# Second block of a hybrid model: state-space inputs and outputs in pieces, a later matrix load, biases on ScalarE

## What was changed

The input step becomes two pieces and the output step four, each a step of the list that the scheduler can place between parts of tiles. The second round's matrix load is placed behind the second round's uin instead of behind tile 4 (OPEN), and its wait on the queue is gone, as the queue issues it after that uin. The first input piece also comes behind the products of tile 5 (OPEN + 1). The bias additions of ua, za, ub, zb, gb and ga go from VectorE (tensor_scalar) to ScalarE (activation with Identity). The scheduler's durations of the pieces are set to match.

```diff
--- before.py
+++ after.py
@@ -226,7 +226,7 @@
             + [f"{s}{c}" for c in range(SG) for s in ("cre", "cim", "gre", "gim", "kmm", "kcopy", "matsout")])
 Z_DMA = ("bcin", "tabsout", "zeroout", "matsout")
 
-S_STAGES = ["input", "turn", "turned", "scan", "back", "state", "output", "copyy"]
+S_STAGES = ["input0", "input1", "turn", "turned", "scan", "back", "state"] + [f"output{l}" for l in range(PER)] + ["copyy"]
 IN_STAGES = ["uout", "ulanded", "uin", "landed"]
 OUT_STAGES = ["yout", "ylanded", "yin", "landed", "skip", "gelu"]
 OUT_DMA = ("yout", "ylanded", "yin", "landed")
@@ -365,8 +365,8 @@
                ("Z", "pow"): 2.0, ("Z", "oct"): 1.6, ("Z", "maps"): 1.8, ("Z", "decay"): 1.2, ("Z", "cre"): 4.0, ("Z", "cim"): 4.8,
                ("Z", "gre"): 4.2, ("Z", "gim"): 4.2, ("Z", "bcin"): 5.0, ("Z", "tabsout"): 8.0, ("Z", "zeroout"): 7.0, ("Z", "matsout"): 7.0,
                ("Z", "kmm"): 4.0, ("Z", "kcopy"): 2.1,
-               ("S", "input"): 2.4, ("S", "turn"): 1.8, ("S", "turned"): 1.0, ("S", "scan"): 1.8, ("S", "back"): 2.0,
-               ("S", "state"): 1.0, ("S", "output"): 4.0, ("SU", "uout"): 0.4, ("SU", "ulanded"): 4.5, ("SU", "uin"): 3.8,
+               ("S", "input"): 0.7, ("S", "turn"): 1.8, ("S", "turned"): 1.0, ("S", "scan"): 1.8, ("S", "back"): 2.0,
+               ("S", "state"): 1.0, ("S", "output"): 1.15, ("SU", "uout"): 0.4, ("SU", "ulanded"): 4.5, ("SU", "uin"): 3.8,
                ("SU", "landed"): 2.2, ("SY", "yout"): 0.4, ("SY", "ylanded"): 3.5, ("SY", "yin"): 3.8, ("SY", "landed"): 2.2}
     return special.get((kind, name), LENGTH[engine_of(e)])
 
@@ -586,7 +586,7 @@
         if kind == "load" and j > AHEAD:
             out = [("split_low", j - RAW, None)]
         if kind == "mats":
-            out = [("N", 0, "adds"), ("mm", OPEN, PARTS - 1), ("S", j - 2, "output")][min(j, 2):][:1]
+            out = [("N", 0, "adds"), ("SU", 1, "uin"), ("S", j - 2, S_STAGES[-2])][min(j, 2):][:1]
         if kind == "split_high":
             out = ([("load", j, None)] if j >= AHEAD else []) + [("mm", previous(S_SLOT, j), PARTS - 1)]
         if kind == "split_low":
@@ -620,15 +620,17 @@
             if j == ("ua", 0):
                 out.append(("mm", 1, PARTS - 1))
             if j == ("gb", 0):
-                out.append(("S", 2, "output"))
+                out.append(("S", 2, S_STAGES[-2]))
         if kind == "SU":
             if s == "uout":
                 out.append(e_last(("ua", j)))
             if s == "uin" and j >= 2:
-                out.append(("S", j - 2, "output"))
+                out.append(("S", j - 2, S_STAGES[-2]))
         if kind == "S":
-            if s == "input":
+            if s == "input0":
                 out += [("SU", j, "landed"), ("mats", j, None)]
+                if j == 0:
+                    out.append(("mm", OPEN + 1, PARTS - 1))
             if s == "copyy" and j >= 2:
                 out.append(("SY", j - 2, "ylanded"))
         if kind == "SY":
@@ -652,6 +654,8 @@
     kind, j, s = e
     if kind == "E" and s == "low":
         return "pool" if j[0] == "ub" else "vector"
+    if kind == "E" and s == "bias":
+        return "act"
     return engine_of(e)
 
 
@@ -1940,10 +1944,8 @@
                             if j == 0:
                                 sp.wait_ge(earlier["mats_out"], MATS_BEFORE + MATS_EACH * SG)
                                 sp.wait_ge(x_ready, KT)
-                            elif j == 1:
-                                sp.wait_ge(tile_done, outputs_to(OPEN))
-                            else:
-                                sp.wait_ge(state_stage, SS.before(j - 2, "output") + 1)
+                            elif j >= 2:
+                                sp.wait_ge(state_stage, SS.before(j - 2, S_STAGES[-2]) + 1)
                             last = MATS["lags"][0]
                             sp.dma_start(mats[j % 2][:, 0:last], matsD[j, :, 0:last]).then_inc(mats_in[j % 2], 16)
                             for d in range(SUB):
@@ -2022,10 +2024,14 @@
                             i, o = j[1], j[1] % 2
                             act.wait_ge(branch_stage[o], BA[o].before(j, s))
                             act.activation(OH[:, i, :], merged[o][:, :], ACT.Copy).then_inc(branch_stage[o], 1)
-                        elif kind == "E" and s in ("tanh", "high", "square"):
+                        elif kind == "E" and s in ("tanh", "high", "square", "bias"):
                             kd_, i = j
                             act.wait_ge(tile_stage, E2.before(j, s))
-                            if kd_ == "glu" and s == "tanh":
+                            dst = {"ua": u[:, i % SG, :], "za": za[:, i % SG, :], "ub": tmp[:, :], "zb": zb[i % SG][:, :],
+                                   "gb": acc[:, i, :], "ga": sga(i)}.get(kd_)
+                            if s == "bias":
+                                ins = act.activation(dst, dst, ACT.Identity, bias=p2("b_in", IN2[kd_] + i))
+                            elif kd_ == "glu" and s == "tanh":
                                 n = S_OUT_AT[j]
                                 act.wait_ge(tile_done, OUT_BASE + n + 1)
                                 ins = act.activation(tmp[:, :], ps[:, n % S_BANKS, :], ACT.Tanh, scale=0.5, bias=half_glu[:, i:i + 1])
@@ -2107,25 +2113,23 @@
                             kd_, i = j
                             n = S_OUT_AT[j]
                             b = ps[:, n % S_BANKS, :]
-                            if s in ("tanh", "high", "square") or (kd_ == "ub" and s == "low"):
+                            if s in ("tanh", "high", "square", "bias") or (kd_ == "ub" and s == "low"):
                                 continue
                             v.wait_ge(tile_stage, E2.before(j, s))
                             if j == ("ua", 0) and s == "scale":
                                 pre_vector(v, 1)
                             if s == e2_stages(j)[0]:
                                 v.wait_ge(tile_done, OUT_BASE + n + 1)
-                            if s in ("scale", "bias") and kd_ != "pw":
+                            if s == "scale" and kd_ != "pw":
                                 dst = {"ua": lambda: u[:, i, :], "za": lambda: za[:, i, :], "ub": lambda: tmp[:, :],
                                        "zb": lambda: zb[i][:, :], "gb": lambda: acc[:, i, :], "ga": lambda: sga(i)}[kd_]()
                                 if s == "scale" and j == ("gb", 0):
-                                    v.wait_ge(state_stage, SS.before(2, "output") + 1)
+                                    v.wait_ge(state_stage, SS.before(2, S_STAGES[-2]) + 1)
                                 if s == "scale" and kd_ == "ua":
                                     in_time = lambda ap: ap.rearrange("p (c s) -> p c s", s=SUB)
                                     ins = v.tensor_tensor(dst.rearrange("p (s c) -> p c s", c=NSUB), in_time(b), in_time(rstd[:, :]), ALU.mult)
-                                elif s == "scale":
+                                else:
                                     ins = v.tensor_tensor(dst, b, rstd[:, :], ALU.mult)
-                                else:
-                                    ins = v.tensor_scalar(dst, dst, p2("b_in", IN2[kd_] + i), None, ALU.add)
                             elif s == "silu" and kd_ != "glu":
                                 z = (za[:, i, :] if kd_ == "za" else zb[i][:, :])
                                 ins = v.scalar_tensor_tensor(out=z, in0=tmp[:, :], scalar=1.0, in1=z, op0=ALU.add, op1=ALU.mult)
@@ -2214,9 +2218,10 @@
                             products(pe, S_SLOT[j], part, ps[:, n % S_BANKS, :], rH, rL, depth, kt0=(s // each) * depth, parts=each)
                             if j == 0 and s == PARTS - 1:
                                 square_sums(pe, 0)
-                        elif kind == "S" and s in ("input", "output"):
+                        elif kind == "S" and s[:-1] in ("input", "output"):
                             pe.wait_ge(state_stage, SS.before(j, s))
-                            for n in range(2 * PER if s == "input" else 0):
+                            h = int(s[-1])
+                            for n in range(PER * h, PER * (h + 1)) if s[:-1] == "input" else ():
                                 l, e = n // 2, n % 2
                                 rows = slice(HD * e, HD * (e + 1))
                                 of_group = Us[j % 2][:, n * NSUB:(n + 1) * NSUB]
@@ -2226,7 +2231,7 @@
                                 for i, name in enumerate(("gre", "gim")):
                                     ins = pe.matmul(ps[rows, WBANK, i * half + l * NSUB:i * half + (l + 1) * NSUB],
                                                     mat(j, name)[:, l * P + HD * e:l * P + HD * (e + 1)], of_group, start=True, stop=True)
-                            for l in range(PER if s == "output" else 0):
+                            for l in (h,) if s[:-1] == "output" else ():
```

## The program it belongs to

```python
def second_block(x, ...):
    h = _rmsnorm(x, norm_g)
    proj = h @ w_in + b_in
    ua, za, ub, zb, ga, gb = jnp.split(proj, SPLITS, axis=-1)
    ya = _s5_branch(ua, ...) * jax.nn.silu(za)
    yb = _pool_branch(ub, pool_w, pool_scale) * jax.nn.silu(zb)
    merged = (jax.nn.sigmoid(ga) * (ya @ w_branch_a)
              + jax.nn.sigmoid(gb) * (yb @ w_branch_b))
    return _rmsnorm(x + merged @ w_out, final_norm_g)

def _s5_branch(u, ...):          # s_t = abar * s_(t-1) + bbar u_t, complex; y_t = Re(c s_t)
    bu_re, bu_im = (einsum('blgc,gpc->blgp', ug, b) for b in (bbar_re, bbar_im))
    _, _, s_re, s_im = lax.associative_scan(_complex_linear_combine, (a_re, a_im, bu_re, bu_im), axis=1)
    y = einsum('blgp,gcp->blgc', s_re, c_re) - einsum('blgp,gcp->blgc', s_im, c_im)
    y = jax.nn.gelu(y.reshape(bsz, seq, SSM_WIDTH) + d_skip * u)
    return y * jax.nn.sigmoid(y @ w_glu + b_glu)
```

## Baseline

| | |
|---|---|
| median of 3 runs | 2522.82 us (2521.14 to 2523.16) |
| profiled execution, its own time | 2522.34 us |
| its span | 2520.6 us |
| PE (TensorE matmul) busy | 2421.3 us, 96% |
| DVE (VectorE) busy | 1256.3 us, 50% |
| ACT (ScalarE) busy | 1057.5 us, 42% |
| POOL (GpSimd) busy | 1153.6 us, 46% |

### Its profile

The page is one execution under the profiler, slowest core; times in us unless marked ns, Lnnn a source line. Parts: engine busy times, 40 slices in busy tenths (PEclk is TensorE's granted clock), DMA queues, the critical chain, the costliest instruction groups (busy, mean ns, idle before and its releaser), DMA issues.

```text
span 2520.6 us, 35035 instructions
## 1 busy us (share of the span) xinstructions
PE 2421.3 (96%) x13972; PEld 1924.9 (76%) x13972; DVE 1256.3 (50%) x2172; ACT 1057.5 (42%) x2254; POOL 1153.6 (46%) x848
## 2 busy tenths in 40 slices
PE   7999999999999999988999999999999999799998
PEld 5777777777778888766878777787777788677886
DVE  4767654673341111266667446633485511566453
ACT  5565643543343323345566434443533332313342
POOL 4323323334666555543323233356665564433464
PEclk9999999999999999989999999999999999878999
DMA  4211112122223233311111122223234332362232
GB/s 138 67 51 51 51 43 68 59 76 76 92 76 100 92 94 99 101 59 51 58 44 60 43 68 67 68 84 110 66 111 122 121 98 93 99 185 85 93 99 75
DMA packets 76514, 207.47 MB, mean 82 GB/s; under 512 B 16704, under 2 KB 27712, under 8 KB 75840
## 3 DMA queue, kind: packets, MB, share of 16 engines
q1 hardware_dynamic: 76352, 205.24, 25.9%
HBM read 194.72 MB, written 10.49 MB: 81 GB/s over the span
## 4 chain that ended last, share of the span: by engine, by line
PE 81%; DVE 9%; ACT 4%; POOL 2%; issue 2%; DMA 1%; SPq 0%; DVEq 0%; ACTq 0%; POOLq 0%
PE ps L933 23%; PE ps L935 21%; PE ps L934 21%; PE ps L1855 2%; PE ps L1859 2%; PE ps L1908 1%; PE ps L1920 1%; PE ps L1836 1%; POOL wL L906 1%; ACT wH L899 1%; PE ps L1914 1%; ACT prob L1404 1%; DVE ctw L1143 1%; DVE ctmp L1143 1%; PE ps L1885 1%
## 5 line engine op out<-in xcount | busy, mean ns | idle before, releaser
L906 POOL TENSOR_TENSOR wL<-raw,wH 128x512 fp32r<-128x512 f32 x660 | 901.7, 1388 | 1143.7 <-ACT wH L899 1143.4
L899 ACT ACTIVATE wH<-raw 128x512 fp32r<-128x512 f32 x660 | 379.7, 624 | 769.5 <-PE ps L935 766.1
L933 PE MATMUL ps<-hH,wH 128*128 128x512 f32 x1592 | 667.5, 419 | 11.0 <-DVE tmp L1693 8.8
L935 PE MATMUL ps<-hH,wL 128*128 128x512 f32 x1592 | 633.4, 398 | 0.0
L934 PE MATMUL ps<-hL,wH 128*128 128x512 f32 x1592 | 631.2, 396 | 0.0
L933 PEld LDWEIGHTS ps<-hH,wH 128*128 128x128 f32 x1592 | 303.7, 191 | 82.8 <-issue 22.7
L935 PEld LDWEIGHTS ps<-hH,wL 128*128 128x128 f32 x1592 | 303.4, 191 | 67.8
L934 PEld LDWEIGHTS ps<-hL,wH 128*128 128x128 f32 x1592 | 304.9, 191 | 54.9 <-issue 0.7
L933 PE MATMUL ps<-OH,wH 128*128 128x512 f32 x576 | 230.8, 401 | 4.9 <-DVE acc L1722 1.8
L935 PE MATMUL ps<-OH,wL 128*128 128x512 f32 x576 | 227.8, 396 | 0.0
L934 PE MATMUL ps<-OL,wH 128*128 128x512 f32 x576 | 227.8, 395 | 0.0
(11 more groups left out here) (405 smaller groups left out, 3461.8 us busy)
## 6 DMA issues: line engine op xcount, KB each, us to landing
raw<-w SPq DMA_DIRECT2D x345, 512.0 KB, 3.5
mats<-matsD SPq DMA_DIRECT2D x4, 1408.0 KB, 6.6
x<-xT SPq DMA_DIRECT2D x8, 256.0 KB, 5.8
matsD<-Cd SPq DMA_DIRECT2D x8, 256.0 KB, 2.7
matsD<-wide SPq DMA_DIRECT2D x4, 512.0 KB, 3.6
mats<-lagsD SPq DMA_DIRECT2D x32, 64.0 KB, 6.4
outT<-acc SPq DMA_DIRECT2D x8, 256.0 KB, 2.2
matsD<-tab SPq DMA_DIRECT2D x8, 128.0 KB, 1.9
```

The lines of the kernel that those rows point to most:

```text
L899: act.activation(weights_at(slot)[0][:, k, :], raw[:, n % RAW, k, :], ACT.Copy).then_inc(high_done, 1)
L906: pool.tensor_tensor(low[:, k, :], raw[:, n % RAW, k, :], high[:, k, :].bitcast(F32), ALU.subtract).then_inc(low_done, 1)
L933: pe.matmul(out, wh, rH[:, t, :], start=(t == 0), stop=False)
L935: mm = pe.matmul(out, wl, rH[:, t, :], start=False, stop=(t == depth - 1))
```

## Forecast, written ahead of the run

TensorE was taken to bound the kernel. Gains of 8 (input wait), 4 (states) and 9 (clock) sum to 21 us, less some 3 us of exchanges: 18 to 19 us, so 2504 us, range 2493 to 2515 us.

## Measured

The kernel needs nearly the same time, 0.3% less.

The changed kernel takes 2516.68 us (median of 9 runs) against 2522.82 us; the ratio is 0.997, with a 95% interval of 0.9958 to 0.9982. It is faster, by about 6 us, a third of the 19 us forecast, and 2516.68 us lies just above the range. One of its nine runs stood at 6539.74 us and is left out of the ratio; the median is hardly moved by it.

The account below looks back on a forecast made before the run.

Parts of the forecast that it names:

- The clock: Output pieces: half clock and slow products behind each block cost about 14 us; pieces between products regain 9.
- The wait for the first inputs: Before group 0's inputs: u goes out some 5 us sooner, tile 5's products run ahead; 7 to 8 of 8.0 us go.
- The waits for VectorE's states: Before the outputs: with biases off VectorE and outputs in pieces, 4 of the 7.4 us go.
- Biases on ScalarE: Each bias is one more exchange between VectorE and ScalarE, which also splits weights: some 3 us come back.
- What TensorE gains: After the second block's groups: the gain should last to the end, since TensorE is nearly always busy afterwards.
- One reading of the prediction: Second block: TensorE is idle or at a low clock only around the state-space groups.

## Afterwards

### Why the prediction was right in direction and wrong in size

The change made the kernel 6 us faster, not 19. The main cause: TensorE still stood still for 2.5 and 2.1 us, waiting for VectorE's states, right ahead of the output pieces of groups 1 and 2; behind each wait the granted clock went to 1.2 GHz for 14 and 17 us, and the pieces, now spread among full products, put those at half speed too. With nothing altered but the order, so that more full products stand ahead of the outputs, the kernel took 2500.1 us, 16.6 us less, TensorE was busy for 14.5 us less with the same products, and the low clock between 2200 and 2300 us shrank from 37 to 7 us. The second cause is a wait of 5.8 us ahead of the first input products, which was forecast to go nearly whole and stayed.

- The clock. The prediction put its cost at 14 us and had the pieces give back 9 of them. This is the step that failed. The size of the cost was about right (36 us of work at the low level, up to 18 us), but the same 36 us of work ran there afterwards. The prediction took the small products as the sole cause; the runs point to two, the wait ahead and the small products in a row, and cutting the outputs acts only on the second. In the five profiled kernels with pieces there are 20 groups of output pieces. All eleven with a wait of 0.5 us or less held the full clock, all five behind waits of 2.1 to 3.1 us lost it, and of four behind 1.2 to 2.0 us two did, one of them behind the shortest, 1.2 us. So the length of the wait alone does not decide it; in the kernel of 2500.1 us group 2's wait was gone, but group 1's had only shrunk from 2.5 to 1.9 us, and no run took a wait away with the rest of the order kept. Outputs in one row of 48 products, with a wait of 0.5 us or less ahead, lost the clock in three cases of six: with more products ahead but outputs whole the kernel took 2509.1 us, 9 us more than with pieces. The Trainium skill, in "TensorE: Matmul & The Clock Gate", section "HAM oscillation — how this bites in real kernels", describes a kernel in which each wait between short bursts of products brings the lower clock, so that the next burst starts slow and the wait is paid a second time. The trace agrees as to the products behind a wait (2.5 us of wait, then 14 us at half clock), but what stood ahead of the wait here was no short burst: it was over 30 us of products without a wait.
- The wait for the first inputs. It was 8.0 us and was to go nearly whole (7 to 8 us). Wrong: 5.8 us stayed. The prediction took the 1.9 MB of matrices just ahead of the write of u for the second group's, which the change moves; they were the first group's, which it does not. Counted from the beginning of the second block (the products that spread the norm), the input products started after 21.0 us, against 21.2 us before. The 2.2 us gained are three parts of a tile that now run before the wait. With the first group's matrices issued ahead of a blocked weight load, the write landed in 4.3 instead of 6.5 us and the wait was gone.
- The waits for VectorE's states. Of 7.4 us, 4 were to go, by relieving VectorE of the biases and by outputs in pieces. It was 2.3 us, and with the biases back on VectorE these waits were 4.6 us, no longer than with them on ScalarE (5.1 us): this term was over-sized, and its first reason is not borne out. VectorE was relieved of 42 us, but not at the place that matters. In the changed kernel's timeline (start us, us, engine, line) ahead of group 1's outputs it first idles for GpSimd and then runs slowly beside it, and between the steps for the states stand the pooling branch's sums (L2142 and L2143), some 3.7 us in all from 2228.65 us on (counted from start to start), more than the wait of 2.5 us. An order without them there was not tried.

```profile
2226.72 0.69 DVE L2132 TENSOR_TENSOR tmp<-ps,rstd 128x512 f32<-128x512 f32 x1 [4.02 <-POOL SL L1995]
...
2228.65 0.15 DVE L2142 COPY sq<-tmp 128x1 f32<-128x1 f32 x1
2228.71 0.68 DVE L2143 TENSOR_TENSOR sq<-tmp 128x511 f32<-128x511 f32 x1
...
2233.54 1.52 DVE L2085 TENSOR_TENSOR zr<-mats,t 128x256 f32<-128x256 f32 x1
...
2236.65 0.41 DVE L2109 TENSOR_TENSOR Xs<-zr,zi 128x256 f32<-128x256 f32 x1
2236.99 1.48 DVE L2110 TENSOR_TENSOR Xs<-sr,si 128x256 f32<-128x256 f32 x1
```

- Biases on ScalarE were to cost 3 us in exchanges between the engines. Not seen: with them back on VectorE the kernel took 2514.2 us against 2516.7 us, with overlapping intervals, and the second block the same time within 0.1 us. An operation of 0.7 us on ScalarE in place of 0.5 to 1.5 us on VectorE decided nothing.
- What TensorE gains was to last to the end of the kernel: right as far as it goes. The 16.6 us of the reordered kernel reached the end. But a gain can be lost on the way there: with that order and the first group's matrices issued ahead of a weight load, a wait of 5.9 us vanished and only 2.6 us came of it, as 14 us at the low clock arose at group 1's pieces.

The terms as measured, 2.2 + 2.3 + 0 + 0 = 4.5 us, stand beside 5.0 us between the two profiled spans (2.9 us from the block's beginning on, and 2.0 us ahead of it, where the change does nothing) and 6.1 us between the medians. Which of the small parts (inputs behind tile 5, the later second load, the cut outputs) gave those few microseconds was not separated: with the outputs whole again the kernel took 2520.3 us, 3.7 us more, at the limit of what these runs can tell. One reading of the prediction was too narrow: TensorE was idle or slow not only around the state-space groups but also ahead of the pooling products, 2.2 us of wait and 3.4 us at the low level behind it, of which 2.0 and 3.4 us stayed after the change.

### What to carry to other kernels

A short wait of TensorE ahead of small products can cost far more than its own length, since the products behind it may run at half clock, as they did here behind every wait of 2.1 us or more ahead of output pieces: first order the work so that no wait stands there, then cut the small products into pieces. Before a transfer is moved, name from the list or the trace which transfer stands on the queue at that moment; two loads from the same line look alike in the profile. And check a gain of 3 us in the stretch that the edit touches as well as in the median, when runs of one kernel differ by 7 us.

### What the runs showed of the hardware

With the same 13972 products in another order TensorE's busy time was 2406.6 instead of 2421.1 us; the granted clock was at its low level for 7 instead of 37 us between 2200 and 2300 us. An operation of VectorE on 128x256 from SBUF took 0.41 us alone and 1.48 us where a GpSimd subtraction began 0.14 us ahead of it (L2109 and L2110 above, and these lines of the same timeline for GpSimd):

```profile
2231.36 3.41 POOL L910 TENSOR_TENSOR wL<-raw,wH 128x512 fp32r<-128x512 f32 x2 [4.68 <-ACT wH L903]
2236.85 2.74 POOL L910 TENSOR_TENSOR wL<-raw,wH 128x512 fp32r<-128x512 f32 x2 [2.08 <-ACT wH L903]
```

The Trainium skill, in "SBUF — State Buffer", section "SBUF: two separate sides", has an operation of VectorE with two inputs in SBUF and one of GpSimd that reads SBUF share one pair of ports, which whoever starts first holds for the whole instruction. The trace agrees: the operation ended 0.25 us after the first of the two subtractions (1.37 us each), and another of VectorE (L2085 above, 1.52 us) ended 0.29 us after the second of an earlier pair. A DMA of 256 KB to DRAM took 6.5 us with 1.9 MB of matrices issued just ahead of it, and 4.3 us with only a weight load of 512 KB just ahead.
